# Compression of cached tokens in a sparse attention stage: two neighbouring tokens contracted at once, the position embedding as one more column

## The edit

The two neighbouring tokens 2j and 2j + 1 now lie one above the other in `xT`: rows 0 to 63 the even token's channels, rows 64 to 127 the odd token's, a slot for each group and kind. A product contracts 128 rows with 64 columns, and 16 x 2 x 2 = 64 products make a sequence, the two groups on the two halves of the array's columns. Since a transposed bank has group 0 in its upper 64 rows and group 1 in its lower, ScalarE copies the upper 64 rows and VectorE the lower (`take` on VectorE is new: four copies of 64 x 512 a sequence, put between its steps of the softmax and the block choice). TensorE waits for both copies. The position embedding's 128 products are gone: its 16 pairs stand as extra columns behind each slot, and the first compression has a 65th column that reads them. Keys and values of both groups come out in one PSUM bank at 128 rows, so that VectorE adds the bias with two instructions of 128 rows instead of four of 64. The two halves of a compression are now keys and values instead of positions 0 to 15 and 16 to 31.

```diff
-    NB, NL = PAST // HD, 32
+    NB, NJ = PAST // HD, 16
...
-        self.wc = sb("wc", [P, 2, self.NL, HD])
-        self.per = sb("per", [2 * self.NL, 2, HD])
+        self.wc = sb("wc", [P, 2, self.NJ, HD])
+        self.per = sb("per", [2 * self.NJ, P])
...
+        sp.dma_start(self.wc[:, :, :, :], t["c_cmp_w"][0].rearrange("k (j q) e -> q k j e", q=P)).then_inc(self.w_in, 16)
         for g in range(2):
-            sp.dma_start(self.wc[HD * g:HD * g + HD, :, :, :], t["c_cmp_w"][0].rearrange("k (l d) e -> d k l e", d=HD)
-                         ).then_inc(self.w_in, 16)
             sp.dma_start(self.gain[HD * g:HD * g + HD, :], t["c_knorm"][0, 0, :].unsqueeze(1)).then_inc(self.w_in, 16)
...
-        for g in range(2):
-            sp.dma_start(self.per[:, g, :], t["c_cmp_pe"][0].rearrange("k l d -> (k l) d")).then_inc(self.const_in, 16)
+        sp.dma_start(self.per[:, :], t["c_cmp_pe"][0].rearrange("k (j r) d -> (k j) (r d)", r=2)).then_inc(self.const_in, 16)
...
-    NB, NL, XB = PAST // HD, 32, 3
+    NB, NJ, XB = PAST // HD, 16, 3
+    WIN, PE0, VC0 = PAST // 2, NCMP + 1, P
...
-        xT = sb("xT", [P, 4, 512])
+        xT = sb("xT", [P, 4, WIN + NJ])
...
+        dve_t = Steps(sem("dve_t"), "tc0 tc1 tc2 tc3")
...
-                pe.transpose(cps[:, 0:2 * NL], per[:, :, :].rearrange("n g d -> n (g d)"), ident[0:2 * NL, 0:2 * NL]).then_inc(pe_pe, 1)
+                pe.transpose(cps[:, 0:2 * NJ], per[:, :], ident[0:2 * NJ, 0:2 * NJ]).then_inc(pe_pe, 1)
...
                     s, kind, r = m % XB, n // 2, n % 2
                     if n >= 2:
                         act_c.after(pe, m, f"tc{n - 2}")
+                        dve_t.after(pe, m, f"tc{n - 2}")
...
-                def compress(m, lo, hi):
-
-                    if lo == 0:
-                        act_c.after(pe, m, "tc3")
-                        if m:
-                            dve_s.after(pe, m - 1, "i2")
-                        if m >= 2:
-                            dve_s.after(pe, m - 2, "out")
-                    for n in range(lo, hi):
-                        for g, k in ((0, 0), (1, 1), (0, 1), (1, 0)):
-                            r, cr = slice(HD * g, HD * g + HD), slice(HD * (g ^ k), HD * (g ^ k) + HD)
-                            last = pe.matmul((ms if g else cps)[cr, 0:NCMP], wc[r, k, n, :],
-                                             xT[r, 2 * k + n % 2, n // 2:n // 2 + 8 * (NCMP - 1) + 1:8],
-                                             start=n == 0, stop=n == NL - 1)
-                    if hi == NL:
+                def compress(m, k):
+
+                    act_c.after(pe, m, f"tc{2 * k + 1}")
+                    dve_t.after(pe, m, f"tc{2 * k + 1}")
+                    if m and k == 0:
+                        dve_c.after(pe, m - 1, "vcf")
+                        dve_s.after(pe, m - 1, "i2")
+                    n_win = NCMP if m else PE0 + 1
+                    for j in range(NJ):
+                        for g in range(2):
+                            last = pe.matmul(cps[HD * g:HD * g + HD, k * VC0:k * VC0 + n_win], wc[:, k, j, :],
+                                             xT[:, 2 * k + g, j:j + 8 * (n_win - 1) + 1:8], start=j == 0, stop=j == NJ - 1)
+                    if k:
                         pe_c.did(last, "comp")
 
                 def squares(m):
+                    dve_c.after(pe, m, "vcf")
...
-                pe.wait_ge(pe_ev, 1)
-                pe.wait_ge(w_in, 16 * 4)
+                pe.wait_ge(w_in, 16 * 3)
                 pe.wait_ge(q_ev, 6)
-                for k in range(2):
-                    for n in range(NL):
-                        for g in range(2):
-                            r = slice(HD * g, HD * g + HD)
-                            last = pe.matmul((ms if g else cps)[r, 256 + k:257 + k], wc[r, k, n, :],
-                                             peT[r, k * NL + n:k * NL + n + 1], start=n == 0, stop=n == NL - 1)
-                last.then_inc(pe_pe, 1)
                 x_in[0].wait(pe, 0, 16 * 8)
                 for n in range(4):
                     transpose_pairs(0, n)
-                pe.wait_ge(pe_ev, 3)
-                compress(0, 0, NL)
+                pe.wait_ge(pe_ev, 2)
+                compress(0, 0)
+                compress(0, 1)
...
-                    compress(m, 0, NL // 2)
+                    compress(m, 0)
                     if more:
                         keys_a(m, 1)
                         keys_w(m)
-                    compress(m, NL // 2, NL)
+                    compress(m, 1)
...
-                    act_c.did(act.activation(xT[:, n, :], tp[n % 2][:, :], ACT.Copy), f"tc{n}")
+                    act_c.did(act.activation(xT[HD * (n % 2):HD * (n % 2) + HD, n // 2 * 2, 0:WIN], tp[n % 2][0:HD, :], ACT.Copy), f"tc{n}")
...
-                dve.tensor_copy(peT[:, :], cps[:, 0:2 * NL]).then_inc(pe_ev, 1)
-                dve.wait_ge(pe_pe, 2)
-                for g in range(2):
-                    dve.tensor_copy(peb[HD * g:HD * g + HD, :], (ms if g else cps)[HD * g:HD * g + HD, 256:258]
-                                    ).then_inc(pe_ev, 1)
-                dve.wait_ge(pe_ev, 3)
+                for k in range(2):
+                    dve.tensor_copy(xT[:, 2 * k:2 * k + 2, WIN:WIN + NJ],
+                                    cps[:, k * NJ:(k + 1) * NJ].unsqueeze(1).to_broadcast([P, 2, NJ])).then_inc(pe_ev, 1)
...
+                def take(m, n):
+                    kind, r = n // 2, n % 2
+                    pe_c.after(dve, m, f"tc{n}")
+                    if n == 0:
+                        pe_c.after(dve, m - 1, "comp")
+                    dve_t.did(dve.tensor_copy(xT[HD * r:HD * r + HD, 2 * kind + 1, 0:WIN], tp[n % 2][HD:P, :]), f"tc{n}")
+
                 def compressed(m):
 
                     step = stepper(dve_c, m)
                     pe_c.after(dve, m, "comp")
-                    for g, k in ((0, 0), (1, 0), (0, 1), (1, 1)):
-                        r = slice(HD * (g ^ k), HD * (g ^ k) + HD)
-                        last = dve.tensor_scalar((vcf if k else kcf)[r, :], (ms if g else cps)[r, 0:NCMP],
-                                                 peb[r, k:k + 1], None, ALU.add)
-                        if g:
-                            step("vcf" if k else "kcf", last)
+                    if m == 0:
+                        dve.tensor_copy(peb[:, :], cps[:, PE0:PE0 + VC0 + 1:VC0]).then_inc(pe_ev, 1)
+                        dve.wait_ge(pe_ev, 3)
+                    step("kcf", dve.tensor_scalar(kcf[:, :], cps[:, 0:NCMP], peb[:, 0:1], None, ALU.add))
+                    dve_c.did(dve.tensor_scalar(vcf[:, :], cps[:, VC0:VC0 + NCMP], peb[:, 1:2], None, ALU.add), "vcf")
...
                     pe_s.after(dve, n, "tpc")
                     dve_s.did(dve.tensor_copy(pcT[:, :], ms[0:NCMP, 192:192 + NR]), "pcT")
+                    take(m, 0)
                     step("wn", dve.tensor_tensor_reduce(pW[:, CWIN:NKW], sM[0:NR, 64 + DEC_S:64 + 2 * DEC_S], mnew[:, :],
                                                         1.0, -3e38, ALU.add, ALU.max, mx[:, 2:3]))
                     step("mW", dve.tensor_tensor(mx[:, 7:8], mx[:, 1:2], mx[:, 2:3], ALU.max))
                     dve_s.did(dve.tensor_scalar(nb[:, 2:3], mx[:, 7:8], -SCALE, None, ALU.mult), "bW")
                     pe_s.after(dve, n, "imp1")
                     step("i1", dve.tensor_copy(imp[:, :], ms[0:NR, 256:256 + NB + 1]))
+                    take(m, 1)
                     pe_s.after(dve, n, "imp2")
                     step("i2", dve.tensor_copy(sel[:, 0:NB + 1], ms[0:NR, 288:288 + NB + 1]))
 
+                    take(m, 2)
                     step("mn", dve.tensor_reduce(sel[:, 40:41], sel[:, 1:NB - 1], AX.X, ALU.min))
                     step("eq", dve.scalar_tensor_tensor(out=sel[:, 20:20 + NB - 2], in0=sel[:, 1:NB - 1],
                                                         scalar=sel[:, 40:41], in1=idx[:, 1:NB - 1],
                                                         op0=ALU.is_equal, op1=ALU.mult))
+                    take(m, 3)
```

More of the change, by code:

```diff
@@ L1680, in sample_c @@
         idx, mnew, mwin, pt, q = early.idx, early.mnew, early.mwin, early.pt, early.q
-        peT = sb("peT", [P, 2 * NL])
         peb = sb("peb", [P, 2])
@@ L1722, in sample_c @@
         PROMPT = DEC_B
-        NCONST = 10
+        NCONST = 9
         def store_last(eng, g):
@@ L1840, in keys_a @@
                     act_c.after(pe, m, f"tc{2 + r}")
+                    dve_t.after(pe, m, f"tc{2 + r}")
                     for c in range(4):
@@ L1864, in small, with values @@
                     pe_s.did(pe.matmul(sM[0:NR, 0:NCMP], qs, kcT[:, :], start=True, stop=True), "scC")
-                def values(region, wT, v, rows, steps, step, swapped=False):
+                def values(region, wT, v, rows, steps, step):
                     for g in range(2):
                         last = pe.matmul(cps[32 * g:32 * g + 32, 256 + region * HD:256 + region * HD + HD],
```

(23 more changed lines are left out.)

## The computation

```python
def compress_blocks(k_raw, v_raw, cmp_w, cmp_pe, kn_cmp):
    T = k_raw.shape[1]
    nc = (T - CMP_BLK) // CMP_STRIDE + 1                     # 63
    idx = jnp.arange(nc)[:, None] * CMP_STRIDE + jnp.arange(CMP_BLK)[None, :]

    def comp(x, w, pe):
        blocks = x[:, idx] + pe[:, None, :]
        return jnp.einsum('bnlgd,lde->bnge', blocks, w.reshape(CMP_BLK, HEAD_DIM, HEAD_DIM))

    kc = rms_norm(comp(k_raw, cmp_w[0], cmp_pe[0]), kn_cmp)
    vc = comp(v_raw, cmp_w[1], cmp_pe[1])
    return kc, vc, ...
```

## Baseline

| what | value |
| --- | --- |
| median of three runs | 1944.64 us (1939.58 to 1945.23) |
| profiled execution, span | 1939.3 us |
| TensorE busy over the span | 1667.8 us (86%) |
| VectorE, ScalarE busy over the span | 848.8 us (44%), 494.5 us (25%) |
| mean granted TensorE clock over the span | 0.925 of 2.4 GHz |
| first compression product, last one (start) | 716.6 us, 892.0 us |
| window 773 to 794 us (one sequence takes about 21 us) | TensorE busy 20.30 us, VectorE 8.39, ScalarE 6.73 |

### Profiler output for the unedited kernel

How to read it: one execution, slowest core, us unless ns; L and a number is a source line. 1 busy time by engine, 2 the same in 40 slices (tenths; PEclk the granted TensorE clock), 3 DMA queues, 4 the chain that set the end, 5 groups by cost and what they waited for, 6 DMA issues and landing times. The chain is left out here.

```text
span 1939.3 us, 32420 instructions
## 1 busy us (share of the span) xinstructions
PE 1667.8 (86%) x11834; PEld 994.7 (51%) x11835; DVE 848.8 (44%) x2363; ACT 494.5 (25%) x1134; POOL 188.0 (10%) x260
## 2 busy tenths in 40 slices
PE   6999999999947779998988898879971998999990
PEld 3555555555535467775555566545530444444440
DVE  1455655565532213333676555533331332333334
ACT  1212212122202213333766556511100111111110
POOL 0011110111100001210000000000004000010003
PEclk9999999999978969997899999989985999999995
DMA  9210101110065862550655423223271478863227
GB/s 315 67 46 18 39 28 35 39 36 23 24 213 190 211 164 59 147 171 23 209 194 166 134 87 110 93 81 111 94 235 34 159 256 296 280 236 114 98 76 287
DMA packets 145002, 251.97 MB, mean 130 GB/s; under 512 B 31756, under 2 KB 112668, under 8 KB 144348
## 3 DMA queue, kind: packets, MB, share of 16 engines
q1 hardware_dynamic: 130124, 177.34, 29.1%
q0 software_dynamic: 10048, 56.12, 8.5%
q10 hardware_dynamic: 4704, 16.80, 2.1%
HBM read 205.34 MB, written 74.23 MB: 144 GB/s over the span
## 5 line engine op out<-in xcount | busy, mean ns | idle before, releaser
L390 PE MATMUL p_acc<-sa_room,p_hT 128*128 128x384 f32 (+2 forms) x1152 | 424.7, 523 | 11.4 <-DMA b_s<-in_state_b 5.2
L390 PEld LDWEIGHTS p_acc<-sa_room,p_hT 128*128 128x128 f32 x1152 | 217.0, 192 | 193.3 <-issue 104.6
L2418 PE MATMUL m_hid<-m_w,m_xT 128*128 x512 | 230.5, 604 | 15.1 <-DMA m_w<-in_moe_w 12.7
L2418 PEld LDWEIGHTS m_hid<-m_w,m_xT 128*128 128x128 f32 x512 | 98.6, 194 | 141.9 <-issue 141.9
L2362 PE MATMUL m_acc<-m_wo,m_catT 128*128 128x512 f32 (+1 forms) x288 | 134.2, 622 | 9.6 <-DVE m_st L2645 5.8
L2790 DVE COPY m_xT<-m_tp 128x512 f32<-128x512 f32 x32 | 22.1, 692 | 274.8 <-PE m_tp L2410 274.8
L1247 ACT ACTIVATE pa_p<-pa_p,pa_nb 128x64 f32<-128x64 f32 (+8 forms) x192 | 123.5, 644 | 37.7 <-DVE pa_nb L1282 36.6
L2435 PE MATMUL m_acc<-m_w,m_hT 128*128 x256 | 118.3, 605 | 2.4 <-ACT m_hT L2522 2.4
L1163 PE MATMUL pa_tp<-pa_ident,pa_p 128*128 128x128 f32 (+1 forms) x660 | 107.3, 294 | 10.3 <-ACT pa_pT L1236 6.4
L1163 PEld LDWEIGHTS pa_tp<-pa_ident,pa_p 128*128 128x128 f32 (+1 forms) x660 | 71.5, 144 | 49.0 <-issue 20.0
L1236 ACT ACTIVATE pa_pT<-pa_tp 128x512 f32<-128x512 f32 (+2 forms) x144 | 74.6, 537 | 85.3 <-PE pa_tp L1163 85.0
(11 more groups left out here) (382 smaller groups left out, 2396.6 us busy)
## 6 DMA issues: line engine op xcount, KB each, us to landing
m_w<-in_moe_w SPq DMA_DIRECT2D x48, 1024.0 KB, 9.9
sa_room<-in_cache_a SPq DMA_DIRECT2D x16, 1536.0 KB
out_a_s<-in_cache_a POOLq DMA_DIRECT2D x8, 3048.0 KB
sc_x<-in_cache_c SPq DMA_DIRECT2D x64, 256.0 KB, 4.0
tmp_ys<-m_cat ACTq DMA_DIRECT2D x16, 512.0 KB, 2.9
tmp_ys<-m_x ACTq DMA_DIRECT2D x16, 512.0 KB, 3.8
sa_room<-in_w_in SPq DMA_DIRECT2D x3, 2048.0 KB, 18.0
sa_room<-in_w_in SPq DMA_DIRECT2D x4, 1536.0 KB, 12.8
```

The costliest lines, as they stand in the source:

```text
L390: last = pe.matmul(bank(i, c)[:, 0:cw], hT[i % 2][:, k, :], w[:, k, c0:c0 + cw], start=k == 0, stop=k == KD - 1)
L2418: last = pe.matmul(hid[s][:, :], xT[:, k, :], w13[:, bass.ds(e % WB * KD + k, 1), :].rearrange("p o n -> p (o n)"), start=k == 0, stop=k = ...
```

## Forecast, written ahead of the run

TensorE was taken to bound the stage, busy 20.30 of 21 us a sequence. Gains of 24 (compression), 8 (embedding) and 2 us (bias additions), less 6 (copies), made 28 us: 1916 us, between 1903 and 1934.

## On the chip

The edit saved 1.3% of the run time.

The kernel takes 1916.64 us after the change (four runs, 1914.22 to 1923.16) and 1942.99 us before in the same comparison: ratio 0.9874, 95% interval 0.9841 to 0.9907. The profiled execution shrinks from 1939.3 to 1912.5 us, by 26.8 us. By that ratio the change is worth 24 us. The prediction was 1916 us, so the time came out as forecast. The profile shows that the terms of its sum did not.

The account below looks back on a forecast made before the run.

Parts of the forecast that it names:

- The position embedding's products: Ahead of the first transposes: 256 records taking 13.8 us at clock 0.50 go, about half is given back, gain 8 us.
- the granted clock would rise at the same time of day: After the embedding's removal: later work moves into the slow period, giving back about half of the 13.8 us.
- Half the compression products: Compression: 128 records at 41 ns replace 256 at 31 ns, saving 2.7 us a sequence, 24 us for nine.
- VectorE's copies: Four copies of about 0.6 us, two between steps TensorE needs soon: loss of 0.8 us a sequence, 6 us in all.
- fewer bias additions: Two VectorE bias additions fewer before TensorE's squares: gain of about 0.3 us a sequence, 2 us.
- The way to slower that was named: Compression: column halves wait 4 x 31 ns for weights, saving nothing; copies hold TensorE, clock rises later: 1951 us; slower, 0.04.

## Looking back

### Why the time was as predicted, and the reasons were not

The kernel became 1.26% faster (24 us by the ratio, 26.8 in the traces), as forecast. The main cause is not the halved number of products in the sequences, which saved nothing, but two costs ahead of the first sequence: of the 26.8 us, 15.3 lie in the head of the stage, where the position embedding's products stood, and 8.1 before the stage, beside the load of its weights. That the total agreed was luck.

- **The position embedding's products, forecast 8 us, worth about 14.** Put back alone into the kernel after, they made the head of the stage 13.6 us longer in the trace (29.3 us against 15.7) and the kernel 15 us slower by the ratios to the kernel before, give or take 7. The forecast gave half of them back, on the reading that the granted clock would rise at the same time of day, so that later work would move into the slow period. That step was wrong. With those products the clock stood at 0.50 (1.2 GHz) through 13.7 us of gapless one-column products and rose only 2 to 4 us into the first compression; without them it rose 2 us into the first compression too, only earlier. Nothing was given back. The same removal in the kernel before gave only 7 us, but not by the forecast's way: the clock rose 3.7 us into the first compression there too, and TensorE stood twice for 1.4 us inside that compression with nothing to wait for. What made it stand is open.
- **The weight load, not in the forecast, worth about 6 us.** The old layout needed the weights twice, 2 MB; the new one loads 1 MB, and in packets of 1 KB instead of 256 B. The load runs beside the last part of the stage before. With 1 MB put back in small packets, TensorE stood there 2.9 us again with nothing to wait for, ran its next scores at a mean clock of 0.79 instead of 1.00 (7.03 us for 34 records instead of 6.45 for 36), and this stage began at 694.2 us instead of 688.3. Over all traces the stage began between 688.3 and 690.5 us with 1 MB, and between 694.2 and 697.4 with 2 MB. By the ratios to the kernel before (0.992 against 0.9874) the whole kernel lost 9 us, give or take 7, which holds the 6. How the load stops TensorE is not shown: the profile names no releaser. But in the traces of all nine kernels 33 of 38 pauses of this kind (640 to 900 us, 0.5 us and more) ended 1.2 to 1.8 us after a 16 KB packet of the instruction queue had landed, which points to a lack of instructions; no run tests it.
- **Half the compression products, forecast 24 us, worth nothing.** The forecast priced the new products of 128 rows by the value products of the selected attention, which also have 128 rows, at 41 ns a record; they took 61. Two things were wrong with that price. It was an average with slow-clock time in it (34 ns at full clock), and the moving columns of those value products lie side by side, while those of the compression are every eighth float. Read side by side at the same sizes, the new products took 33 ns a record; with 31 strided columns instead of 63 they also took 33; with 32 weight columns instead of 64 still 61. So weight loading is hidden and a strided column costs nearly twice a neighbouring one. On the stride the Trainium skill has a rule in "SBUF — State Buffer", in the note on cachelines in the section on the DMA port swizzle: lines of 16 bytes, and a penalty for each access that goes to a new one. A stride of 8 floats is 32 bytes, and the runs agree (61 against 33 ns), though no other stride was run.
- **Why the halving itself gives nothing.** The old products were held back by the same stride: with columns side by side they took 17.6 ns a record instead of 31. In both cases one of two products that stand side by side on 128 rows costs about twice one of four on quarters of the array (61 against 31 strided, 33 against 17.6 not). The number of products halves, and so does the number that run at once. Their size is not what counts here: the value products of the selected attention, two at once on 32 columns each, took 34 ns at full clock, and those of the sample attention, four at once on 128 rows and 32 columns, 3.90 us for 216 records, or 18 ns. "TensorEngine Tiling (Array Packing)" of the Trainium skill, Key Properties, has tiles working independently and in parallel; these numbers agree.
- **VectorE's copies, forecast as a loss of 6 us, and fewer bias additions, as a gain of 2.** The forecast's net was a loss of 4 us. A sequence at full clock takes 20.66 us instead of 20.36, which would be 2.4 us over eight (an estimate from that difference). The mechanism holds: TensorE waits 0.6 us a sequence for the importance step behind a copy and 0.1 us longer for the key transposes, and no longer 0.5 us for the squares. A copy took 0.69 us, not 0.6.
- **The first sequence, not in the forecast, worth 2.2 us.** It takes 20.72 us instead of 22.97, because the granted clock no longer falls at its start (mean 1.00 against 0.85): before, it stood at 0.50 from 727.4 to 734.2 us, a second slow stretch that the forecast overlooked. This belongs to the new form and not to the removed products: with them put back it still took 20.72 us, and with them removed from the old form 23.08. TensorE's wait for the squares just ahead of it is 1.13 us instead of 1.66; that this shorter wait kept the clock up was not tested.
- **The way to slower that was named, in its first half, is what happened.** It said that a column half could take a new product only every 4 x 31 ns, so that the products save nothing. Each half does take one every 123 ns, though not for the weights. It was given too little weight; without the two terms that were too small or missing, the kernel would have moved by only a few microseconds.

In the span's sum: 8.1 us before the stage, 15.3 in its head, 2.2 in the sequences, 1.3 behind it, 26.8 in all. Of these the runs show about 6 (load) and 13.6 (embedding). The time behind the stage varied between 1035.2 and 1049.5 us over the profiled kernels without a change there, so a few microseconds of any single comparison are not the stage's own. The right total was the sum of a term of 24 us that was nought and two others, each some 6 us too small, with the rest in the first sequence's clock and in terms of one or two microseconds.

### What to carry to other kernels

A small product that fills a quarter of the array is not wasteful when three others run beside it: count streamed columns and the products that run at once, not products alone, before merging them. Price a new matmul from a row with the same stride of its moving operand, the same number of products at once and the same granted clock; here the stride was nearly a factor of two. With the moving columns side by side the kernel was 30 us faster still, more than the whole change gave, but that run contracted the wrong tokens: what it costs to store the tokens in that order was not measured. Fewer instructions can pay where busy time does not show it: with columns side by side, the old form with its 128 products a sequence stood 11.9 us with nothing to wait for, the new one with 64 stood 0.6. Look at what else a new layout changes, above all loads that run under the stage before, and at single-column work, which here took its full time at the low clock.

### What the runs showed of the hardware that was not expected

- Moving columns every 32 bytes take some 1.8 times the time of neighbouring ones on TensorE in float32: 61 against 33 ns a record of 63 columns on 128 rows and half the columns of the array, 31 against 17.6 ns on quarters.
- At full clock and with neighbouring columns a record took 33 to 34 ns with two products at once, on 64 or on 32 weight columns, and 18 ns with four at once, on 64 rows and 64 columns or on 128 rows and 32 columns.
- 13.7 us of gapless one-column products left the granted clock at 0.50; it rose 2 to 4 us after products with 63 columns had begun.
- While 2 MB of weights came in packets of some 256 B (156 GB/s), TensorE paused for 1.5 and 2.7 us with nothing to wait for; with 1 MB in packets of 1 KB (218 GB/s) it did not, or in one of five kernels for 0.7 us.
- Of 38 pauses of TensorE without a releaser, 0.5 us and longer, in nine kernels between 640 and 900 us, 33 ended 1.2 to 1.8 us after a 16 KB packet of the instruction queue had landed.
